# A hybrid convolution and latent-attention layer: products with high halves first, outputs split block by block

## The diff under test

All of it is order and storage; each product and each sum stays.

- `passes` issues the two products with the high half of the first operand, then the one with the low half. In units of `qlat`, `v`, `c`, `b`, `z`, `ga`, `zz`, `gb`, `ya` and `kv`, and in the tiles of `mo` and most of `wo`, all k-steps' high products stand first, behind `whi` alone, and all low ones behind `wlo`. The units `q`, `qr` and `qt` wait for `wlo` as before.
- A sum over keys does the high products of its group behind `pt_hi`, then the low ones behind `t_free`.
- An output block is split when it is turned: ScalarE writes `ol_hi` out of PSUM, VectorE `ol_lo` out of PSUM, and VectorE gives the bank back. `o_lat` and its paired copies are gone.
- The exponentials of block 4 and of block 6 are taken at the third turn of the unit ahead instead of at its end.
- The final tiles get eight raw places of their own (`raw_f`, where the turned keys lay), so their loads wait for the last scores. The first two are split during the last unit's turns.
- The first four heads' products with `ol_hi` stand ahead of those with `ol_lo`.

The diff, cut to its core:

```diff
-_held, _turn = {}, [0] * DEEP
+RAW_F = 8
+FINAL = TILE_AT[W_TILES[W_FINAL]]
+_held, _turn = {}, [0] * (DEEP + RAW_F)
-    _p = (_s - FIRST) % (DEEP if _s < DEEP_TO else RAW)
+    _p = DEEP + (_s - FINAL) % RAW_F if _s >= FINAL else (_s - FIRST) % (DEEP if _s < DEEP_TO else RAW)
...
+EARLY_EXP, EARLY_EXP_TO = {}, {}
+for _u in range(len(A_UNITS) - 1):
+    if len(A_UNITS[_u + 1]) > 1:
+        _blocks = [[n for n, c in enumerate(CHUNKS[_u + 1]) if c[0] == b] for b in A_UNITS[_u + 1][:-1]]
+        for _n in _blocks:
+            if _n[-1] + 1 < len(GROUPS[_u]):
+                EARLY_EXP[_u, _n[-1] + 1] = (_n[0], _n[-1] + 1)
+                EARLY_EXP_TO[_u + 1] = _n[-1] + 1
...
+                elif place >= DEEP:
+                    sp.wait_ge(s_full, len(CHUNK_N))
                 sp.dma_start(raw_tile(s)[:, 0:tile_width(t)], source[kind][n]).then_inc(raw_in[place], 16)
...
+        def out_columns(x, a, b):
+            return x[:, a, :, b * RUN:(b + 1) * RUN]
+        def turned_out(k, a):
+            return psum[:, 4 + k % 2, a * P:(a + 1) * P].rearrange("p (h r) -> p h r", r=RUN)
...
-                        for pair in OL_PAIRS[i]:
-                            x, hi, _ = latents(two_heads(pair), False)
-                            act.activation(hi, x, ACT.Copy).then_inc(ol_hi_r, 1)
...
+                    if EARLY_EXP.get((u, i)):
+                        exponentials(u + 1, *EARLY_EXP[u, i])
+                    if u == len(A_UNITS) - 1 and 1 <= i <= F_EARLY:
+                        prepare(W_TILES[W_FINAL + i - 1])
                 elif what == "out":
                     k = TURNS[what, u, i]
                     for a in range(KL):
-                        ins = act.activation(o_lat[:, a, :, i, :],
-                                             psum[:, 4 + k % 2, a * P:(a + 1) * P].rearrange("p (h r) -> p h r", r=RUN),
-                                             ACT.Copy, scale=k_gain[:, a:a + 1])
-                    ins.then_inc(t_free[k % 2], 1)
+                        act.activation(out_columns(ol_hi, a, i), turned_out(k, a), ACT.Copy,
+                                       scale=k_gain[:, a:a + 1]).then_inc(ol_hi_r, 1)
                 elif what == "softmax" and u + 1 < len(A_UNITS):
-                    exponentials(u + 1, 0, EXP_AHEAD if len(A_UNITS[u + 1]) == 1 else len(CHUNKS[u + 1]))
-            act.wait_ge(pv_done, len(SEGMENTS))
-            act.wait_ge(t_free[(len(TURNS) - 1) % 2], (len(TURNS) + 1) // 2)
-            x, hi, _ = latents(slice(0, HEADS), True)
-            act.activation(hi, x, ACT.Copy).then_inc(ol_hi_r, 1)
+                    exponentials(u + 1, EARLY_EXP_TO.get(u + 1, 0), EXP_AHEAD if len(A_UNITS[u + 1]) == 1 else len(CHUNKS[u + 1]))
...
-                    if u == len(A_UNITS) - 1:
-                        for pair in OL_PAIRS[i]:
-                            latents_low(dve, two_heads(pair), pair, ol_lo_r)
+                    if u == len(A_UNITS) - 1 and i >= len(GROUPS[u]) - F_EARLY:
+                        prepare(W_TILES[W_FINAL + i - len(GROUPS[u]) + F_EARLY])
                 elif what == "sum":
+                elif what == "out":
+                    k = TURNS[what, u, i]
+                    dve.wait_ge(ol_hi_r, KL * i + KL)
+                    for a in range(KL):
+                        ins = dve.scalar_tensor_tensor(out=out_columns(ol_lo, a, i), in0=turned_out(k, a), scalar=k_gain[:, a:a + 1],
+                                                       in1=out_columns(ol_hi, a, i).bitcast(F32), op0=ALU.mult, op1=ALU.subtract)
+                    ins.then_inc(t_free[k % 2], 1)
-            for f in range(F_EARLY):
-                prepare(W_TILES[W_FINAL + f])
-            latents_low(dve, slice(0, HEADS // 2), HEADS // 2, ol_lo_r)
-            latents_low(dve, slice(HEADS // 2, HEADS), HEADS // 2, ol_lo_r)
...
+            def highs(out_, a, b, start):
+                pe.matmul(out_, a[0], b[1], start=start, stop=False)
+                pe.matmul(out_, a[0], b[0], start=False, stop=False)
+            def low(out_, a, b, stop):
+                return pe.matmul(out_, a[1], b[0], start=False, stop=stop)
-                pe.matmul(out_, a[0], b[1], start=start, stop=False)
-                pe.matmul(out_, a[1], b[0], start=False, stop=False)
-                return pe.matmul(out_, a[0], b[0], start=False, stop=stop)
+                highs(out_, a, b, start)
+                return low(out_, a, b, stop)
...
-                    split_ready(j)
+                    high_ready(j)
                     for k in range(KD):
-                        ins = passes(o[:, 0:width], columns(w, k), (h_hi[:, k, 0:width], h_lo[:, k, 0:width]),
-                                     k == 0, k == KD - 1)
+                        highs(o[:, 0:width], columns(w, k), (h_hi[:, k, 0:width], h_lo[:, k, 0:width]), k == 0)
+                    low_ready(j)
+                    for k in range(KD):
+                        ins = low(o[:, 0:width], columns(w, k), (h_hi[:, k, 0:width], h_lo[:, k, 0:width]), k == KD - 1)
...
-                    pe.wait_ge(t_free[k % 2], k // 2 + 1)
+                    def turned(m):
+                        return tuple(x[:, g % 3, m * P:(m + 1) * P] for x in (pt_hi, pt_lo))
+                    def lows(first, end):
+                        pe.wait_ge(t_free[k % 2], k // 2 + 1)
+                        for m in range(first, end):
+                            b, key, _ = keys[m]
+                            ins = low(psum[:, 6 + b % 2, 0:KV_LORA], turned(m), (kn_hi[:, key, :], kn_lo[:, key, :]), key == b)
+                            if m + 1 == len(keys) or keys[m + 1][0] != b:
+                                ins.then_inc(pv_done, 1)
+                    pe.wait_ge(pt_hi_r, g + 1)
+                    done = 0
+                            if m:
+                                lows(done, m)
+                                done = m
...
+                        highs(psum[:, 6 + b % 2, 0:KV_LORA], turned(m), (kn_hi[:, key, :], kn_lo[:, key, :]), key == 0)
+                    lows(done, len(keys))
...
+            pe.wait_ge(ol_hi_r, KL * SB)
+            for h in range(HEADS // 2):
+                j = W_FINAL
+                low_ready(j)
+                for a in range(KL):
+                    w = columns(w_split(j), KL * h + a)
+                    pe.matmul(psum[:, h, 0:OWN], w[1], ol_hi[:, a, h, :], start=a == 0, stop=False)
+                    pe.matmul(psum[:, h, 0:OWN], w[0], ol_hi[:, a, h, :], start=False, stop=False)
-            for h in range(HEADS):
-                j = W_FINAL + h // 4
-                split_ready(j)
-                if h in (0, HEADS // 2):
-                    pe.wait_ge(ol_lo_r, HEADS // 2 + 1 + h // (HEADS // 2))
-                if h >= 4:
-                    pe.wait_ge(f_free[h % 4], h // 4)
+            for h in range(HEADS // 2):
+                for a in range(KL):
+                    w = columns(w_split(W_FINAL), KL * h + a)
+                    ins = pe.matmul(psum[:, h, 0:OWN], w[0], ol_lo[:, a, h, :], start=False, stop=a == KL - 1)
+                ins.then_inc(f_full, 1)
+            for h in range(HEADS // 2, HEADS):
+                j = W_FINAL + 1
+                low_ready(j)
+                pe.wait_ge(f_free[h % 4], h // 4)
-                split_ready(j)
+                high_ready(j)
-                for k in range(HEADS):
-                    if n == 0:
+                o = psum[:, 4 + n % 4, 0:OWN]
+                if n == 0:
+                    low_ready(j)
+                    for k in range(HEADS):
+                        w = columns(w_split(j), k)
+                        pe.wait_ge(og_hi_r, k + 1)
+                        pe.matmul(o, w[1], o_hi[:, k, :], start=k == 0, stop=False)
+                        pe.matmul(o, w[0], o_hi[:, k, :], start=False, stop=False)
+                    for k in range(HEADS):
-                    ins = passes(psum[:, 4 + n % 4, 0:OWN], columns(w_split(j), k), (o_hi[:, k, :], o_lo[:, k, :]),
-                                 k == 0, k == HEADS - 1)
+                        ins = pe.matmul(o, columns(w_split(j), k)[0], o_lo[:, k, :], start=False, stop=k == HEADS - 1)
+                else:
+                    for k in range(HEADS):
+                        highs(o, columns(w_split(j), k), (o_hi[:, k, :], o_lo[:, k, :]), k == 0)
+                    low_ready(j)
+                    for k in range(HEADS):
+                        ins = low(o, columns(w_split(j), k), (o_hi[:, k, :], o_lo[:, k, :]), k == HEADS - 1)
+            def last_rows(k, tb):
+                return tuple(x[:, k, tb * P:(tb + 1) * P] for x in (m_hi, m_lo))
+            for k in range(late):
+                j = W_FINAL + 2 + KD + k
+                high_ready(j)
+                pe.wait_ge(m_lo_r, k + 1)
+                for tb in range(TB):
+                    for f in range(2):
+                        m, w = last_rows(k, tb), columns(w_split(j), f, CH)
```

(8 more changed lines are left out.)

66 lines of the change are left out of this document (25 added, 41 removed).

## The computation

```python
h = rms_norm(x, g_pre) * (1 + scale) + shift        # shift, scale, gate = c @ w_ada + b_ada
a_v, a_b, a_c, a_z, q_lat, kv_lat, k_rope, b_z, gate_a, gate_b = split(h @ w_in)
y_a = (a_b * causal_conv3(a_c * a_v) * silu(a_z)) @ w_conv_out
q   = rms_norm(q_lat, g_q) @ w_uq                   # 8 heads, 128 plain + 64 rotary columns
kv  = rms_norm(kv_lat, g_kv) @ w_ukv                # 8 heads, 128 key + 128 value columns
y_b = (softmax(causal(q @ k.T) * s) @ v * silu(b_z)) @ w_mla_out
m   = sigmoid(gate_a) * y_a + sigmoid(gate_b) * y_b
x   = x + gate * rms_norm(m @ w_out, g_post)
```

## The kernel as it stood

| | us |
|---|---|
| median of the runs | 526.82 |
| lowest run | 526.34 |
| profiled execution | 526.23 |
| its span, slowest core (4) | 524.4 |
| spans of the other cores | 521.2 to 523.9 |
| TensorE busy | 493.8 (94%) |
| VectorE busy | 354.6 (68%) |
| ScalarE busy | 287.0 (55%) |

### Its profile

One profiled execution on the slowest core, in us unless ns is written; L12 is line 12 of the kernel. 1 busy time (PEld: TensorE's weight loads), 2 busy tenths in 40 slices (PEclk: granted clock), 3 DMA queues, 4 the chain that ended last, 5 costly groups with the idle time before them and its releaser, 6 DMA issues.

```text
span 524.4 us, 9047 instructions; the slowest of 8 cores (521.2 to 524.4 us)
## 1 busy us (share of the span) xinstructions
PE 493.8 (94%) x3512; PEld 459.1 (88%) x3512; DVE 354.6 (68%) x640; ACT 287.0 (55%) x557; POOL 38.0 (7%) x52
## 2 busy tenths in 40 slices
PE   2989998999999999999999999989999999979995
PEld 0659997999999999989999999879989888869974
DVE  1558789687787876889866886644544444687665
ACT  2345485665755566566797757344433344754362
POOL 1000042000000000069500000000000000000000
PEclk9999999999999999999999999999999999989998
DMA  8999983896888989334686851000000000444732
GB/s 212 323 316 321 309 277 121 243 270 211 264 263 273 281 273 296 140 87 164 180 255 199 233 172 39 1 1 0 2 2 1 0 1 1 160 125 159 240 121 80
DMA packets 24370, 86.75 MB, mean 165 GB/s; under 512 B 2950, under 2 KB 3207, under 8 KB 23816
## 3 DMA queue, kind: packets, MB, share of 16 engines
q1 hardware_dynamic: 24328, 86.17, 53.6%
HBM read 83.02 MB, written 3.15 MB: 164 GB/s over the span
## 4 chain that ended last, share of the span: by engine, by line
PE 63%; DVE 16%; DMA 7%; ACT 7%; issue 5%; SPq 3%; DVEq 0%; ACTq 0%
PE psum L1512 18%; PE psum L1513 18%; PE psum L1514 18%; DVE w_lo L736 4%; DMA raw_b<-in_xt 4%; DMA raw<-in_xt 3%; PE psum L1688 3%; ACT f_hi L836 2%; DVE lat L1206 2%; DVE ang L1198 2%; DVE f_lo L736 2%; ACT w_hi L836 2%; PE psum L1672 2%; PE psum L1670 2%; PE psum L1607 1%
## 5 line engine op out<-in xcount | busy, mean ns | idle before, releaser
L1512 PE MATMUL psum<-h_lo,w_hi 128*128 128x256 f32 (+1 forms) x472 | 136.1, 288 | 2.6 <-DVE w_lo L736 2.6
L1513 PE MATMUL psum<-h_hi,w_lo 128*128 128x256 f32 (+1 forms) x472 | 134.7, 285 | 0.0
L1514 PE MATMUL psum<-h_hi,w_hi 128*128 128x256 f32 (+1 forms) x472 | 134.0, 284 | 0.0
L1512 PEld LDWEIGHTS psum<-h_lo,w_hi 128*128 128x128 f32 x472 | 89.0, 188 | 3.5 <-issue 3.5
L736 DVE TENSOR_TENSOR w_lo<-raw,w_hi 128x1024 fp32r<-128x1024 f32 (+1 forms) x58 | 74.2, 1279 | 23.8 <-ACT w_hi L836 23.5
L1513 PEld LDWEIGHTS psum<-h_hi,w_lo 128*128 128x128 f32 x472 | 88.9, 188 | 0.0
L1514 PEld LDWEIGHTS psum<-h_hi,w_hi 128*128 128x128 f32 x472 | 88.8, 188 | 0.0
L836 ACT ACTIVATE w_hi<-raw 128x1024 fp32r<-128x1024 f32 (+1 forms) x58 | 60.2, 1039 | 11.5 <-PE psum L1514 8.0
L1397 DVE TENSOR_REDUCE row_max<-psum 128x1 f32<-128x512 f32 (+3 forms) x40 | 24.5, 611 | 51.4 <-PE psum L1672 32.1
L1018 ACT ACTIVATE pt_hi<-psum 128x512 fp32r<-128x512 f32 (+3 forms) x38 | 21.0, 554 | 54.0 <-PE psum L1688 54.0
L1512 PE MATMUL psum<-kn_lo,pt_hi 128*128 128x256 f32 x136 | 41.4, 305 | 1.9 <-DVE pt_lo L736 1.0
(11 more groups left out here) (261 smaller groups left out, 1177.0 us busy)
## 6 DMA issues: line engine op xcount, KB each, us to landing
raw<-in_w SPq DMA_DIRECT2D x45, 512.0 KB, 5.6
raw_b<-in_w SPq DMA_DIRECT2D x22, 512.0 KB, 6.4
ada_raw<-in_wada SPq DMA_DIRECT2D x16, 512.0 KB, 17.2
raw<-in_xall SPq DMA_DIRECT2D x10, 512.0 KB, 5.6
raw<-in_mo SPq DMA_DIRECT2D x8, 512.0 KB, 3.9
raw<-in_wo SPq DMA_DIRECT2D x8, 512.0 KB, 3.8
raw<-in_xt SPq DMA_DIRECT2D x7, 512.0 KB, 19.4
raw_b<-in_wada SPq DMA_DIRECT2D x6, 512.0 KB, 6.5
```

Of the source, the lines that this page charges most:

```text
L1512: pe.matmul(out_, a[0], b[1], start=start, stop=False)
L1513: pe.matmul(out_, a[1], b[0], start=False, stop=False)
L1514: return pe.matmul(out_, a[0], b[0], start=False, stop=stop)
```

## Measured

New time over old: 0.9818, so faster.

The changed kernel takes 516.98 us (median of four runs), the kernel before 526.58 us beside it on the same chip: a ratio of 0.9818 with an interval of 0.9801 to 0.9836, forecast 518.2. The profiled execution takes 516.56 us with a span of 514.8 us, against 526.23 and 524.4 before, again on core 4. In many executions, of the kernel before too, one or both dies ran at a lower clock throughout a long stretch; the ratios leave these out, so experiment 9 has one time (512.15 us, against 524.39 and 524.67 before) and experiments 10 and 11 have none, and the stretches of these two are means over the undisturbed cores (0 to 3, and 2 to 7).

What follows compares the result with a forecast made beforehand. TensorE, busy for 94% of the span, bounds the kernel, so only its idle time can be won: 2.0 + 0.8 + 2.05 + 3.4 = 8.25 us off 526.2 gives 518.0, stated as 518.2; range 514 to 524.5.

Steps and rivals of the forecast that it cites:

- fourth place: 450 to 505 us, end of attention through last projections: shorter waits on VectorE's low halves and copies, gain 3.4 us.
- The forecast's last step: From 518.0 us for the profiled execution to a stated 518.2, the median of runs being 0.6 us above that execution.
- First place: 83 to 94 us, latent units: high products no longer wait for VectorE's low halves, gain 2.0 us.
- Second place: 226 to 267 us, VectorE full: only the first gate unit and the one behind it win, 0.8 us for the two.
- The new order itself: All products: placing the two with the same stationary half behind one another was taken to be worth nothing.
- Pairs are cheaper: Rival: the second product on one stationary half saves 0.01 us, some 840 pairs give 8 us, 510; under 515.5, chance 0.11.
- Third place: Wait before the scores at 350 us: early exponentials of block 6 free the score banks, gain 2.05 us in the sum.
- Splitting the outputs: Attention: 32 new VectorE operations of 128x128, about 10 us there, costed at zero; outer bound 6 us, inner 0.
- The step that failed: Behind the first head product: VectorE's gated-head chain is as long as before, so 1.9 us are kept but not increased.
- Handed back: Rival: VectorE's stretch at 226 us stays (2.0 lost), TensorE's clock still falls after 460 us (1.9); 520.5 to 525, chance 0.24.
- Transfers out of order: Rival: the first final tile lands at 464 to 468 us, ScalarE stands 11.5 to 15.6 us; slower than 527, chance 0.07.
- the cover of 1.8 us: First final tile: lands at 451.1 us after 3.9 us, ScalarE asks at 452.94; beyond that each us late is lost.

Runs made afterwards that it cites:

- experiment 9: Changed kernel with heads in order, first merged tile's lows one head behind, query highs first, break filled, plus ScalarE's next final-tile high half before merged rows': 512.15 us.
- experiment 10: Changed kernel with VectorE's low-half split of every block's outputs done twice; no ratio, first to last scores 0.33 us longer, then to first head product 0.51 longer.
- Experiment 11: Changed kernel with the two 1 MB merge-operand transfers issued ahead of the uv and mo tiles; no ratio, last scores to first head product 7.6 us longer.
- Experiment 1: Changed kernel with every unit ahead of attention waiting for both operand halves before its first product, new product order kept: ratio 0.9897 to the kernel before.
- experiment 2: Changed kernel with the exponentials of a small unit taken only after the whole unit, as before the change: ratio 0.9870 to the kernel before.
- experiment 5: Changed kernel with each attention sum group waiting for both halves of its turned probabilities before its first product: ratio 0.9847 to the kernel before.
- experiment 3: Changed kernel with the mo tiles after the first and the wo tiles waiting for both halves before their first product: ratio 0.9850 to the kernel before.
- experiment 4: Changed kernel with each head's low products following its own high products in the first value tile, not after four heads' highs: ratio 0.9797 to the kernel before.

## Review

### Why the prediction was right, and where it was wrong

The time came out 1.2 us under the forecast, and the mechanism is in the main the one that was told: what bounds the kernel is TensorE, and the gain is idle time in four places. One step failed, in the fourth place, and some terms were mis-sized. The forecast's last step is not its own sum: 518.0 for the profiled execution and a median 0.6 us above it make 518.6, not 518.2. By place, forecast against measured:

- **First place, 2.0 against 1.86** (A). Experiment 1 gives it back. The wait left at 90.07 is the one that was named.
- **Second place, 0.8 against 1.68** (B). VectorE's full stretch did start earlier, so the first 2 us survived, and the query unit's own wait was not to be had: it starts at 248.79 behind a stall of 1.62 us, where the kernel before marks none. The size was too small. From the first turned query to the first product of the branch's output (`ya`), 0.47 us were gained that the forecast didn't count, of which the stretch up to the first query unit took 0.21 back; from the query units to the scores it was 1.2 us, more than two stalls, since three gate units wait in experiment 1 (0.36, 0.18 and 0.19 us by idle time, each about 0.16 more by starts); and 0.2 us are the order itself.
- **The new order itself, 0 against 0.2 us in 116.** "Pairs are cheaper" is refuted in its size (0.01 us each) by experiment 1. Every product still has its own weight load (3512 of each in the busy table). What the 0.2 us consist of stays open.
- **Third place, 2.05 against 2.36** (C). 2.01 us are the early exponentials (experiment 2). About half a microsecond of the stretch is the sums' wait (experiment 5), which the forecast placed only at the end of attention; the two together slightly exceed what was gained.
- **Splitting the outputs, 0 with bounds of 0 to 6.** The cover held: about 0.1 us in C by a difference; in D no run separates it, and a second split adds 0.51 there (experiment 10).
- **Fourth place, 3.4 against 3.14** (D to G), right in sum by two misses that cancel. Up to the first head product the forecast had 0.5 + 1.4 = 1.9 us and the trace has 2.61. The copies behind the normalisation are about right: from its end to the first head product it is 1.48 us (452.02 to 453.50) instead of 2.75, a gain of 1.27 where 1.4 was forecast. The term for the normalisation's own end was too small: 1.33 instead of 0.5. Of this 0.78 us lie in the sums, 0.72 of them the wait of experiment 5, and 0.55 between the last sum and the normalisation's start (1.01 us before, 0.46 after). No run isolated the 0.55; VectorE's two low halves until 459.84, which the change took away, are the candidate. In the last projection 1.2 us were forecast for the two stalls and 1.26 measured (experiment 3). **The step that failed** is the claim that "VectorE's chain of gated heads, which is as long as before from the first product", keeps the 1.9 us. At full clock the chain starts 2.43 us behind the first head product, where experiment 4 starts it after 1.01, as the new loop completes no head until four heads' high halves have run. From the first head product to the first `wo` product the change lost 1.08 us in the mean: it needs 31.41 us on the cores that kept the clock and 32.5 to 32.9 on the others, against 30.35 to 31.35 before, where all had fallen. The forecast had the new order of this loop before it and costed only its first product. Experiment 4 needs 30.37 us on the cores that kept the clock, so the order of the loop costs 1.04 us.
- **The clock.** The rival "Handed back" had TensorE fall to the lower level after the break. Before, all eight cores fell (core 4 in the earlier trace rows); after, four of eight did, core 4 among them (0.74 from 453.5 to 460). So its mechanism is real, and its price of 1.9 us was a little high: 1.0 to 1.5 us. It did no net harm because the kernel before paid it on every core, and four cores no longer pay it; which ones differs from profile to profile.
- **Transfers out of order.** ScalarE asked for the first tile 5.6 us after its issue (439.95 to 445.55), about as forecast (447.2 to 452.94), and it had landed. But of the cover of 1.8 us 0.45 was left (0.4 to 2.1 by core): the first tile landed 5.15 us after its issue, at 445.10, where the forecast took the 3.9 us of the earlier trace rows; the two took 6.3 us in the median, and the second was 0.15 us late. This term was mis-sized by the transfers issued beside it, without harm. Experiment 11 puts 2 MB ahead and gets the rival's kind of loss already from a landing 9 us after the issue, not 14. The Trainium skill (DMA: Bandwidth & Descriptors, section Two DMAs through the same engine are not ordered) has descriptors of one queue start in order and be pipelined. Here the trace agrees with the first half: the ten transfers of the burst landed in the order of their issue on all eight cores, and 2 MB ahead moved the first tile's landing on core 4 from 5.15 to 9.1 us after its issue.

The sum of the stretches is 9.03 us against the 8.25 forecast; by the medians it is 9.6, and the rest lies in the start-up and in which core ends last.

### What to carry to other kernels

Where a product is made of parts whose operands become ready one after another, put the parts that are ready first in front of the wait; its worth is the stall that the trace shows, and the order itself is worth next to nothing. Before reordering a loop, ask not only when its first instruction can start but when its first result is complete, because the engine behind waits for that. An edit that wins in one stage can be eaten by a loop of two other engines in the next: look for the period of that loop (here 3.45 us) and open it first.
